# Mixture-of-experts block on one core: the last two experts' projections in another order on TensorE

## The chip, the cores and the metric

The kernel runs on one core of one Trainium2 chip. Its time is the device time in microseconds (us) of one execution. Three executions of the kernel before took 1551.17, 1551.02 and 1554.05 us; the median is 1551.17 us.

## The reference

A decoder block over 512 tokens of width 1024, in fp32: a mixer (differential attention and gated linear attention side by side), cross attention to 256 memory rows, and a mixture of 32 experts, each token going to 4. The change touches the experts alone, of which this is the core:

```
u = xb @ w_up[e] + b_up[e]
glu = jnp.minimum(u[:, :D_FF], SWIGLU_LIMIT)
lin = jnp.clip(u[:, D_FF:], -SWIGLU_LIMIT, SWIGLU_LIMIT)
act = glu * jax.nn.sigmoid(SWIGLU_ALPHA * glu) * (lin + 1.0)
return act @ w_down[e] + b_down[e]
```

The experts' outputs are weighted by their gates and added to the token's residual, and a last RMS norm with a gain gives the output. `w_up[e]` is 1024 x 2048 and `w_down[e]` 1024 x 1024, so an expert's weights are 12 MB and all of them 384 MB.

## The kernel before, in words

The program is written out by hand for each engine, with semaphores between them; nothing is reordered by a scheduler. The first third of the span is the mixer, the cross attention and the router. Then come 32 *runs*, one for each expert, in an order that the kernel finds from the experts' token counts. A run is *wide* (up to 96 tokens: 64 rows "A" and 32 rows "B") or *narrow* (A alone). Run 30 is wide, run 31, the last (`LAST`), is narrow.

**Weights.** SyncE (SP) issues every weight load as a chunk of 1 MB, 8 chunks of `w_up` and 4 of `w_down` a run, into a ring of 16 slots (`moe_slot`, spread over the tiles ring, arena, x_res and actT). Chunk n goes into slot n mod 16, and its issue waits until chunk n-16 is used (`chunk_used`, counted by TensorE). So the order of chunks in `next_chunks` has to be TensorE's order of use: up of run r+1, down of run r, up of run r+2, and so on, and at the end up 31, down 30, down 31.

**A run's steps.** GpSimd gathers the token rows by an indirect DMA; TensorE transposes them (`rows_T`). The up-projection (`up_first` for the first two chunks, `up_pair` for the rest) writes banks 0 to 2 of PSUM. VectorE and ScalarE make the SwiGLU of it (`swiglu`, `gates`). TensorE transposes the activations (`hidden_T`), ScalarE copies part A back (`hidden_out_A`) and VectorE part B (`hidden_out_B`). The down-projection (`down`) writes banks 3 and 4. ScalarE and VectorE scale the results by the gates (`results`, `results_B`). GpSimd adds them to the rows of `acc_rows` in HBM by indirect DMAs that add (`scatter`: one for A, one for B where the run is wide).

**The order on TensorE** is that of `iteration(r)`: up of r+1 with `hidden_T(r)` after its first two chunks, then down of r. While TensorE does down of r, VectorE and ScalarE do the SwiGLU of r+1.

**The end.** Run 31's results are not scattered. They stay in SBUF (`y_last`), and TensorE adds them to the tokens by a selection matrix (`pick31`, L1250). All others come from HBM: once the scatter of run 30 has landed (`all_added`), SP loads `acc_rows` back in four blocks of 128 tokens (`reload`, L606) into `x_fin`, which lies over two slots of the ring. Blocks 0 and 2 are summed by VectorE (`final_sum`, L2022), blocks 1 and 3 by TensorE through the identity (L1256). ScalarE forms the four means of squares one after another (L1282 to L1274), VectorE scales (L2030), SP writes out. A branch on each engine (`If(extra > 0)`) jumps over the code for experts with more tokens than a run holds; in this case there are none.

`awake(times, b)` multiplies the identity by itself into bank b; the result is not read.

Of the kernel before, what the change touches and what calls it, by code (L numbers as in the profile page):

```python
# [175 lines left out]
def decoder_block(nc, A, slots=SLOTS):  # L176
# [31 lines left out]
    with ExitStack() as ctx:  # L208
# [99 lines left out]
        actT_w = actT.rearrange("p k n -> p (k n)")  # L308
        hT_w = hT.rearrange("p b k n -> p (b k n)")
        memT_slot = arena[:, at_kx - 2560:at_kx - 512]  # L310
        x_fin = ring_flat[:, 0:2, :].rearrange("p s n -> p (s n)").rearrange("p (b n) -> p b n", b=NB)
        x_res_w = x_res.rearrange("p b n -> p (b n)")
        moe_slot = [ring_flat[:, q, :] for q in range(DENSE_RING, RING)]
        moe_slot += [bias_src[:, 0:2 * D], arena[:, at_gla - 4 * D:at_gla - 2 * D], memT_slot, arena[:, at_gla - 2 * D:at_gla]]
# [181 lines left out]
        slot_dense = [16 * len(range(s - DENSE_AT, DENSE, DENSE_RING)) if 0 <= s - DENSE_AT < DENSE_RING else 0  # L496
                      for s in range(MOE_RING)]
        MAIN = NE * PER_EXPERT
        EXTRA_SLOTS = (0, 1, 2, 3, 4, 5, 6, 7, 10, 11, 12, 13)

        def slot_of(q, o):
            return q.times(PER_EXPERT, o) % MOE_RING if q.main else EXTRA_SLOTS[o]
# [21 lines left out]
        def _(sp_):  # L524
# [46 lines left out]
            def next_chunks(e, up):  # L571
                for c in range(UP_CHUNKS if up else DOWN_CHUNKS):
                    n = issued[0]
                    issued[0] += 1
                    if n >= MOE_RING:
                        sp_.wait_ge(chunk_used, n - MOE_RING + 1)
                    elif n == DENSE_AT:
                        ready(sp_, group_jobs[("co", 0)])
                    elif n == DENSE_AT + 2:
                        ready(sp_, group_jobs[("co", 1)])  # L580
                    elif n == DENSE_AT + DENSE_RING:
                        ready(sp_, ("router", NB - 1))
                    elif n == DENSE_AT + DENSE_RING + 1:
                        sp_.wait_ge(rows_out, 16 * 2 * NB)
                    elif n == DENSE_AT + DENSE_RING + 2:
                        sp_.wait_ge(xgT_done, 1)
                    slot = n % MOE_RING
                    sp_.dma_start(moe_slot[slot], up_chunk(e, c) if up else down_chunk(e, c)).then_inc(chunk_in[slot], 16)  # L588
# [5 lines left out]
            e = 1  # L594
            for n in range(1, NE):
                later = None
                if n < LAST:
                    later = sp_.value_load(order_i[0:1, n + 1:n + 2], min_val=0, max_val=NE - 1)
                    next_chunks(later, True)
                next_chunks(e, False)  # L600
                e = later
            assert issued[0] == MAIN
            def reload(count):
# [196 lines left out]
        def _(pe):  # L800
# [53 lines left out]
            def index(r):  # L854

                pe.wait_ge(onehot_ready, r.times(1, 1))
                for b in range(NB):
                    mm = pe.matmul(bank[7][:, 0:5], onehot[:, b, 0:P], src_cur[:, b, :], start=(b == 0), stop=(b == NB - 1))
                if r.wide:
                    for b in range(NB):  # L860
                        mm = pe.matmul(bank[7][:, 8:13], onehot[:, b, P:2 * P], src_cur[:, b, :], start=(b == 0), stop=(b == NB - 1))
                mm.then_inc(idx_done, 1)

            def rows_T(r):

                pe.wait_ge(xg_in, r.times(16))
                if r.wide:
                    pe.wait_ge(xg_inB, r.wides(16, -16))
                for i in range(KT // 2):
                    t = pe.transpose(bank[5][:, P * i:P * i + P], xgA[:, P * i:P * i + P], ident[:, :])  # L870
                if r.wide:
                    for i in range(KT // 2):
                        t = pe.transpose(bank[6][:, 64 * i:64 * i + 64], xgB[0:64, P * i:P * i + P], ident[0:64, 0:64])
                t.then_inc(xgT_done, 1)
# [64 lines left out]
            def hidden_ready(r):  # L939
                pe.wait_ge(hTA_ready, r.times(1, 1))  # L940
                if r.wide:
                    pe.wait_ge(hTB_ready, r.wides())
# [264 lines left out]
            up_pair(Run(0), Run(0), 0, 3)  # L1207
            rows_T(Run(1))

            def iteration(r, more=True):  # L1210
                up_first(r + 1, r, UP_CHUNKS)
                hidden_T(r)
                if more:
                    pe.wait_ge(idx_ready, r.times(1, 2))
                    index(r + 2)
                for pair in range(1, KT // 2):
                    up_pair(r + 1, r, UP_CHUNKS, pair)
                if more:
                    hidden_ready(r)
                    rows_T(r + 2)  # L1220
                down(r, r, 2 * UP_CHUNKS)

            for n in range(LAST - 1):
                iteration(Run(n))
            iteration(Run(LAST - 1), more=False)
            pe.wait_ge(lists_ready, 2)
            extra = pe.value_load(ovf[0:1, 2 * MO:2 * MO + 1], min_val=0, max_val=MO)
            hidden_T(Run(LAST))
            down(Run(LAST), Run(LAST), UP_CHUNKS)
            with pe.If(extra > 0):  # L1230
                with pe.Fori(0, extra) as m:
# [29 lines left out]
        def _(a):  # L1261
# [178 lines left out]
            def rows_out_A(r):  # L1440
                a.wait_ge(xgT_done, r.times(1, 1))
                a.activation(xTA.rearrange("p i h g n -> p (i h g n)"), bank[5][:, :], ACT.Copy).then_inc(xTA_ready, 1)
# [24 lines left out]
                    a.activation(yB_odd[0:64, :], bank[4][64:128, :], ACT.Copy,  # L1467
                                 scale=gateB_tab[64:128, bass.ds(r.times(1), 1)]).then_inc(yB_odd_ready, 1)

            def iteration(r, more=True):  # L1470
                results(r + -1, r + -1, 2 * UP_CHUNKS)
                hidden_out_A(r)
                gates(r + 1)
                if more:
                    rows_out_A(r + 2)

            a.sem_inc(yA_ready, 1)
            rows_out_A(Run(1))
# [8 lines left out]
                    iteration(Run(LOOP_FROM + u, turn))  # L1487
            for n in range(LOOP_TO, LAST - 1):
                iteration(Run(n))
            iteration(Run(LAST - 1), more=False)  # L1490
            results(Run(LAST - 1), Run(LAST - 1), 2 * UP_CHUNKS)
            hidden_out_A(Run(LAST))
            a.wait_ge(lists_ready, 2)
            extra = a.value_load(ovf[0:1, 2 * MO:2 * MO + 1], min_val=0, max_val=MO)
# [20 lines left out]
        def _(v):  # L1515
# [338 lines left out]
            def select_down(col):  # L1854
                v.tensor_scalar(sel_down, ones[:, 0:WIDE], col, None, ALU.mult).then_inc(sel_down_ready, 1)

            def part_of_run(r):
                return part_run[:, bass.ds(r.times(1), 1)]
# [95 lines left out]
                own(v.tensor_copy(ovf[:, 2 * MO:2 * MO + 1], ovf_upto[:, NE - 1:NE]))  # L1954
                v.sem_inc(lists_ready, 1)

            def iteration(r, more=True, first=False, table=False):
                if not first:
                    select_up(r + 1, part_of_run(r + 1))
                if more:  # L1960
                    e = v.value_load(order_i[0:1, bass.ds(r.times(1, 2), 1)], min_val=0, max_val=NE - 1)
                    slots_of((r + 2).wide, e, 0)
                if not first:
                    results_B(r + -1, r + -1, 2 * UP_CHUNKS)
                select_down(part_of_run(r))
                hidden_out_B(r)
                if more:
                    rows_of(r + 2)
                if table:
                    overflow_table()  # L1970
                swiglu(r + 1, r, UP_CHUNKS, r + 2 if more else None)

            rows_out_B(Run(1))
            swiglu(Run(0), Run(0), 0, None)
# [9 lines left out]
            moe.base, moe.n = LOOP_TURNS * TURN_STEPS + ahead, 0  # L1984
            for n in range(LOOP_TO, LAST - 1):
                iteration(Run(n))
            iteration(Run(LAST - 1), more=False)
            v.wait_ge(pool_fills, 3)
            own(v.tensor_scalar(half_rows, half_rows, rowA_c, None, ALU.add))
            v.tensor_scalar(pick31, half_rows, idxA_tab[:, LAST:LAST + 1], None, ALU.is_equal).then_inc(pick_last, 1)  # L1990
            results_B(Run(LAST - 1), Run(LAST - 1), 2 * UP_CHUNKS)
            select_down(part_of_run(Run(LAST)))
            hidden_out_B(Run(LAST))
            extra = v.value_load(ovf[0:1, 2 * MO:2 * MO + 1], min_val=0, max_val=MO)
            results_B(Run(LAST), Run(LAST), UP_CHUNKS)
# [65 lines left out]
```

## Time and profile before

| | us |
|---|---|
| median of three executions | 1551.17 |
| the profiled execution | 1549.31 |
| span of the profile | 1547.5 |
| TensorE busy in the span | 1486.3 (96%) |
| share of the DMA engines taken by the weights' queue | 70.6% |

The span runs from the first instruction to the last, and 1.8 us of the profiled execution lie around it. TensorE is busy nearly all the time, and so are the DMA engines over the last two thirds, at about 410 GB/s; each of the two can be the one that the other waits for. The place to look at is the last 60 us, from down of run 29 on. A profile's line numbers are those of the kernel before; in the kernel after they are up to 12 higher.

### The profile page before, as it was taken

Reading aid. Unit: us, or ns where it says so; the run is one execution under the profiler, and the core shown is the slowest. Engines: PE = TensorE matmul, PEld = TensorE weight load, DVE = VectorE, ACT = ScalarE, POOL = GpSimd, SP = SyncE. Lnnn points to the kernel's source line nnn. Section 1 sums busy time; section 2 is a strip of 40 time slices with the busy share of each in tenths; the row PEclk is TensorE's granted clock in tenths of the full one; section 3 lists DMA queues with packets and bytes.
Section 4 is the critical chain, followed back from the end, with each engine's and each line's share of the span. In section 5 each row is a group of like instructions: output and inputs, shape, how many; then the busy total and the mean of one; then the engine's idle time right before and its main releaser. Section 6 shows DMA issues by size and latency. Waiting matters only on the chain.

```text
span 1547.5 us, 27496 instructions
## 1 busy us (share of the span) xinstructions
PE 1486.3 (96%) x10874; PEld 617.6 (40%) x10874; DVE 505.4 (33%) x1340; ACT 247.3 (16%) x556; POOL 174.9 (11%) x191
## 2 busy tenths in 40 slices
PE   9999999999999999998999999999999999999997
PEld 5444476545544444322333242333333334333332
DVE  3224345331124544313332232322223222242223
ACT  3023433311112110101010011010001100011002
POOL 1000000070000002010101111011110111101110
PEclk9999999999999999999999999999999999999999
DMA  6311041053144989999999999999999999999995
GB/s 249 109 54 55 1 163 55 1 177 115 60 158 164 356 340 406 410 407 410 409 415 407 405 403 408 416 409 410 410 405 417 411 413 414 404 416 413 409 409 211
DMA packets 87350, 468.36 MB, mean 303 GB/s; under 512 B 12174, under 2 KB 12274, under 8 KB 37984
## 3 DMA queue, kind: packets, MB, share of 16 engines
q1 hardware_dynamic: 76056, 443.73, 70.6%
q0 software_dynamic: 11104, 22.93, 5.6%
q8 instruction: 88, 1.44, 0.4%
q14 instruction: 30, 0.25, 0.1%
q10 hardware_dynamic: 72, 0.02, 0.0%
HBM read 454.46 MB, written 16.91 MB: 305 GB/s over the span
## 4 chain that ended last, share of the span: by engine, by line
PE 49%; SPq 30%; DMA 16%; issue 2%; DVE 2%; ACT 0%; DVEq 0%; POOL 0%; POOLq 0%; ACTq 0%
SPq L588 29%; PE banks L850 25%; PE banks L910 8%; DMA arena<-in_w_down 6%; PE banks L967 4%; DMA ring<-in_w_up 4%; PE banks L934 3%; DMA ring<-in_w_down 2%; DMA x_res<-in_w_up 2%; DMA arena<-in_w_up 2%; PE banks L977 1%; PE banks L1148 1%; PE banks L1131 1%; PE banks L1060 1%; PE banks L1018 1%
## 5 line engine op out<-in xcount | busy, mean ns | idle before, releaser
L850 PE MATMUL banks<-ring,actT 128*128 128x512 f32 x448 | 198.6, 594 | 1.0 <-DVEq L468 1.0
L910 PE MATMUL banks<-arena 128*32 128x512 f32 x1544 | 173.2, 594 | 3.8 <-DMA arena<-in_w_up 3.8
L1872 DVE TENSOR_SCALAR tokA<-banks 64x512 f32<-64x512 f32 x64 | 43.7, 683 | 380.6 <-PE banks L910 373.5
L910 PE MATMUL banks<-ring,arena 128*32 128x512 f32 x1344 | 149.2, 593 | 1.6 <-DMA ring<-in_w_up 1.6
L736 POOL DMA_INDIRECT arena<-h_rows,arena x31 | 32.9, 1062 | 818.6 <-DVE arena L1843 794.2
L850 PEld LDWEIGHTS banks<-ring,actT 128*128 128x128 f32 x448 | 83.0, 191 | 93.8 <-issue 91.4
L1447 ACT ACTIVATE tokA<-tokA 128x512 f32<-128x512 f32 x32 | 20.2, 631 | 482.4 <-DVE tokA L1872 482.4
L967 PE MATMUL banks<-ring,arena 128*32 128x512 f32 x768 | 93.3, 593 | 3.4 <-DMA ring<-in_w_down 3.3
L934 PE MATMUL banks<-ring,arena 128*32 128x512 f32 x656 | 82.5, 604 | 10.9 <-DMA ring<-in_w_up 10.9
L967 PE MATMUL banks<-arena 128*32 128x512 f32 x736 | 90.0, 593 | 2.7 <-DMA arena<-in_w_down 2.6
L910 PEld LDWEIGHTS banks<-arena 128*32 128x32 f32 x1544 | 47.9, 110 | 110.5 <-issue 100.1
L850 PE MATMUL banks<-actT,ring 128*128 128x512 f32 x192 | 83.5, 593 | 0.0
L910 PEld LDWEIGHTS banks<-ring,arena 128*32 128x32 f32 x1344 | 42.6, 110 | 97.6 <-issue 93.3
L910 PE MATMUL banks<-actT,arena 128*32 128x512 f32 x624 | 70.1, 593 | 0.2 <-DMA actT<-in_w_up 0.2
L934 PE MATMUL banks<-arena 128*32 128x512 f32 x480 | 61.5, 594 | 8.1 <-DMA arena<-in_w_up 8.1
L910 PE MATMUL banks<-x_res,arena 128*32 128x512 f32 x520 | 60.4, 593 | 2.8 <-DMA x_res<-in_w_up 2.8
L850 PE MATMUL banks<-ring,tokA 128*128 128x512 f32 x128 | 56.6, 595 | 0.0
L748 POOL DMA_INDIRECT acc_rows<-arena x31 | 49.8, 1605 | 46.0 <-ACT arena L1464 37.2
L850 PEld LDWEIGHTS banks<-actT,ring 128*128 128x128 f32 x192 | 36.3, 190 | 45.4 <-issue 45.3
L1464 ACT ACTIVATE arena<-banks,arena 128x512 f32<-128x512 f32 x31 | 21.3, 688 | 195.2 <-PE banks L967 195.2
L967 PEld LDWEIGHTS banks<-ring,arena 128*32 128x32 f32 x768 | 30.6, 109 | 50.3 <-issue 22.5
L967 PEld LDWEIGHTS banks<-arena 128*32 128x32 f32 x736 | 29.0, 109 | 47.7 <-issue 20.9
(377 smaller groups left out, 1683.9 us busy)
## 6 DMA issues: line engine op xcount, KB each, us to landing
arena<-in_w_up SPq DMA_DIRECT2D x98, 1024.0 KB
ring<-in_w_up SPq DMA_DIRECT2D x96, 1024.0 KB
ring<-in_w_down SPq DMA_DIRECT2D x48, 1024.0 KB
arena<-in_w_down SPq DMA_DIRECT2D x46, 1024.0 KB
x_res<-in_w_up SPq DMA_DIRECT2D x32, 1024.0 KB
actT<-in_w_up SPq DMA_DIRECT2D x30, 1024.0 KB
actT<-in_w_down SPq DMA_DIRECT2D x18, 1024.0 KB
x_res<-in_w_down SPq DMA_DIRECT2D x16, 1024.0 KB
```

The source lines that it names most:

```text
L588: sp_.dma_start(moe_slot[slot], up_chunk(e, c) if up else down_chunk(e, c)).then_inc(chunk_in[slot], 16)
L736: g.indirect_dma_start(out=xgA[:, :], out_offset=None, in_=h_rows, in_offset=bass.IndirectOffsetOnAxis(ap=idxA_next[:, :], axis=0), bounds ...
L748: g.indirect_dma_start(out=acc_rows, in_=yA[:, :], out_offset=bass.IndirectOffsetOnAxis(ap=idxA_cur[:, :], axis=0), in_offset=None, bounds ...
L850: mm = pe.matmul(o, lhsT, rhs, start=(k == 0), stop=(k == KT - 1))
L910: mm = pe.matmul(bank[g][32 * t:32 * t + 32, :], lhsT, w[:, 512 * t:512 * t + 512], start=False, stop=(k == KT - 1))
L934: mm = pe.matmul(bank[g][32 * t:32 * t + 32, :], lhsT, moe_slot[slot_of(q, o + k)][:, 512 * t:512 * t + 512], start=False, stop=False)
L967: mm = pe.matmul(bank[3][rr:rr + 32, :], hTA[:, k % 4, g, k // 4, :], w[:, 512 * t:512 * t + 512], start=False, stop=(k == KT - 1))
L977: mm = pe.matmul(bank[4][rr:rr + 32, :], hTB[:, k % 4, k // 4, :], w[:, 512 * t:512 * t + 512], start=(k == 1), stop=(k >= KT - 2))
L1018: t = pe.transpose(ps(s + (half,))[:, P * kk:P * kk + P], rows[:, b, P * k:P * k + P], ident[:, :])
L1447: a.activation(sigA, gluA, ACT.Sigmoid, scale=ALPHA).then_inc(sigA_ready, 1)
L1464: a.activation(y_last if r.n == LAST else yA, bank[3][:, :], ACT.Copy, scale=gateA_tab[:, bass.ds(r.times(1), 1)]).then_inc(yA_ready, 1)
L1872: v.tensor_scalar(gluA[64 * g:64 * g + 64, :], bank[g][0:64, :], LIMIT, None, ALU.min).then_inc(gluA_ready, 1)
```

## The change

TensorE does down of run 30 before up of run 31, not after it. SP issues the chunks in that order. ScalarE and VectorE take the results of run 30 before the SwiGLU of run 31, since that is when they come. The SwiGLU of run 31 then has no down-projection beside it, and TensorE does 18 products of the identity there, and 4 more while `hidden_out_A` runs. The reloaded sums `x_fin` now lie in ring[4] and ring[5] (slots 0 and 1, which hold the first chunks of down 30 in the new order) in place of ring[0] and ring[1] (slots 8 and 9). The slots for overflow experts move with them, and are not used here.

```
-        x_fin = ring_flat[:, 0:2, :].rearrange("p s n -> p (s n)").rearrange("p (b n) -> p b n", b=NB)
+        x_fin = ring_flat[:, DENSE_RING:RING, :].rearrange("p s n -> p (s n)").rearrange("p (b n) -> p b n", b=NB)
...
-        EXTRA_SLOTS = (0, 1, 2, 3, 4, 5, 6, 7, 10, 11, 12, 13)
+        EXTRA_SLOTS = tuple(range(2, 14))
...
                 later = None
+                if n == LAST - 1:
+                    next_chunks(e, False)
                 if n < LAST:
                     later = sp_.value_load(order_i[0:1, n + 1:n + 2], min_val=0, max_val=NE - 1)
                     next_chunks(later, True)
-                next_chunks(e, False)
+                if n != LAST - 1:
+                    next_chunks(e, False)
...
-            iteration(Run(LAST - 1), more=False)
+            rows_ready(Run(LAST))
+            hidden_T(Run(LAST - 1))
+            down(Run(LAST - 1), Run(LAST - 1), UP_CHUNKS)
+            up_first(Run(LAST), Run(LAST - 1), UP_CHUNKS + DOWN_CHUNKS)
+            for pair in range(1, KT // 2):
+                up_pair(Run(LAST), Run(LAST - 1), UP_CHUNKS + DOWN_CHUNKS, pair)
             pe.wait_ge(lists_ready, 2)
             extra = pe.value_load(ovf[0:1, 2 * MO:2 * MO + 1], min_val=0, max_val=MO)
+            awake(18, 7)
             hidden_T(Run(LAST))
+            awake(4, 7)
             down(Run(LAST), Run(LAST), UP_CHUNKS)
...
-            iteration(Run(LAST - 1), more=False)
-            results(Run(LAST - 1), Run(LAST - 1), 2 * UP_CHUNKS)
+            results(Run(LAST - 2), Run(LAST - 2), 2 * UP_CHUNKS)
+            hidden_out_A(Run(LAST - 1))
+            results(Run(LAST - 1), Run(LAST - 1), UP_CHUNKS)
+            gates(Run(LAST))
             hidden_out_A(Run(LAST))
...
-            iteration(Run(LAST - 1), more=False)
+            select_up(Run(LAST), part_of_run(Run(LAST)))
+            results_B(Run(LAST - 2), Run(LAST - 2), 2 * UP_CHUNKS)
+            select_down(part_of_run(Run(LAST - 1)))
+            hidden_out_B(Run(LAST - 1))
+            results_B(Run(LAST - 1), Run(LAST - 1), UP_CHUNKS)
+            select_down(part_of_run(Run(LAST)))
+            swiglu(Run(LAST), Run(LAST - 1), UP_CHUNKS + DOWN_CHUNKS, None)
             v.wait_ge(pool_fills, 3)
             own(v.tensor_scalar(half_rows, half_rows, rowA_c, None, ALU.add))
             v.tensor_scalar(pick31, half_rows, idxA_tab[:, LAST:LAST + 1], None, ALU.is_equal).then_inc(pick_last, 1)
-            results_B(Run(LAST - 1), Run(LAST - 1), 2 * UP_CHUNKS)
-            select_down(part_of_run(Run(LAST)))
             hidden_out_B(Run(LAST))
```

On TensorE, just behind down of run 29, before. L925 and L934 are the bias and the first two chunks of up 31, L882 and L886 `hidden_T(30)`, L910 the other six chunks of up 31, L953 and L958 the bias of down 30, L967 and L977 its parts A and B.

```order
L925 MATMUL banks<-arena 32x512 x4
L934 MATMUL banks<-ring,arena 32x512 x8
L925 MATMUL banks<-arena 32x512 x4
L934 MATMUL banks<-ring,arena 32x512 x8
L882 MATMUL banks<-ident,tokA 128x128 x4
L886 MATMUL banks<-ident,tokA 128x64 x4
L910 MATMUL banks<-arena 32x512 x40
L910 MATMUL banks<-x_res,arena 32x512 x8
L953 MATMUL banks<-arena 32x512 x4
L958 MATMUL banks<-arena 32x512 x2
L967 MATMUL banks<-ring,arena 32x512 x8
L977 MATMUL banks<-ring,arena 32x512 x4
```

The same place now (the lines are 3 higher: L885 and L889 are `hidden_T(30)`, L956 to L980 down 30):

```order
L885 MATMUL banks<-ident,tokA 128x128 x4
L889 MATMUL banks<-ident,tokA 128x64 x4
L956 MATMUL banks<-arena 32x512 x4
L961 MATMUL banks<-arena 32x512 x2
L970 MATMUL banks<-ring,arena 32x512 x8
L980 MATMUL banks<-ring,arena 32x512 x4
L970 MATMUL banks<-ring,arena 32x512 x8
L980 MATMUL banks<-ring,arena 32x512 x4
L970 MATMUL banks<-arena 32x512 x8
L980 MATMUL banks<-arena 32x512 x4
```

Between `hidden_T(30)` and down 30 there were six chunks of up 31; now there is nothing.

On TensorE, ahead of the last down-projection, before. The first two rows are the end of down 30, L882 is `hidden_T(31)`, the rest down 31.

```order
L967 MATMUL banks<-ring,arena 32x512 x8
L977 MATMUL banks<-ring,arena 32x512 x4
L1227 TENSOR_LOAD ovf
L1227 ISA x2
L882 MATMUL banks<-ident,tokA 128x128 x4
L953 MATMUL banks<-arena 32x512 x4
L967 MATMUL banks<-arena 32x512 x8
```

The same place now. The first row is the end of up 31, L986 the products of the identity.

```order
L913 MATMUL banks<-ring,arena 32x512 x32
L1233 TENSOR_LOAD ovf
L1233 ISA x2
L986 MATMUL banks<-ident 128x128 x18
L885 MATMUL banks<-ident,tokA 128x128 x4
L986 MATMUL banks<-ident 128x128 x4
L956 MATMUL banks<-arena 32x512 x4
L970 MATMUL banks<-arena 32x512 x8
```

Up 31 now stands directly ahead of the transposes that need its SwiGLU; down 30 stood between them.

## Rows read from the trace of the kernel before

**Rows 1.** The page: its span, and the granted TensorE clock over 40 slices.

```profile
span 1547.5 us, 27496 instructions
...
PEclk9999999999999999999999999999999999999999
```

**Rows 2.** Chain that ended last, from 1519: start, us, what.

```profile
1523.60 5.43 DMA acc_rows<-arena
...
1530.56 7.31 DMA ring<-acc_rows
...
1537.89 1.30 DVE ring L2022 x2
```

**Rows 3.** TensorE's timeline: start, us, line, tiles, count [idle before <-releaser].

```profile
1481.73 0.40 PE L953 MATMUL banks<-arena 128*32 128x512 bf16 x4
...
1492.26 0.59 PE L925 MATMUL banks<-arena 128*32 128x512 bf16 x3
...
1496.43 0.66 PE L882 MATMUL banks<-ident,tokA 128*128 128x128 f32 x4
...
1503.01 1.93 PE L910 MATMUL banks<-arena 128*32 128x512 f32 x16 [0.24 <-DMA arena<-in_w_up]
...
1507.99 1.92 PE L910 MATMUL banks<-x_res,arena 128*32 128x512 f32 x16 [0.56 <-DMA x_res<-in_w_up]
...
1522.90 0.40 PE L953 MATMUL banks<-arena 128*32 128x512 bf16 x4 [1.36 <-ACT arena L1454]
...
1531.77 3.70 PE L1250 MATMUL banks<-aT 64*128 64x512 f32 x16 [1.61 <-ACT aT L1464]
1535.92 1.98 PE L1256 MATMUL banks<-ring,ident 128*128 128x512 f32 x4 [0.45 <-DMA ring<-acc_rows]
```

**Rows 4.** Timeline of TensorE's weight loads: three that waited for a chunk.

```profile
1459.53 0.16 PEld L934 LDWEIGHTS banks<-arena 128*32 128x32 f32 x8 [2.32 <-DMA arena<-in_w_up]
...
1517.83 0.13 PEld L967 LDWEIGHTS banks<-ring,arena 128*32 128x32 f32 x4 [0.36 <-DMA ring<-in_w_down]
...
1528.10 0.30 PEld L967 LDWEIGHTS banks<-actT,arena 128*32 128x32 f32 x8 [0.56 <-DMA actT<-in_w_down]
```

**Rows 5.** VectorE's timeline: copies of run 30, SwiGLU of run 31, the last scaling.

```profile
1494.11 0.45 DVE L1855 TENSOR_SCALAR arena<-ones,kd_tok 128x64 bf16<-128x64 f32 x1
1497.52 0.43 DVE L1897 COPY arena<-banks 128x256 f32<-128x256 f32 x1 [2.96 <-PE banks L886]
1509.98 0.68 DVE L1872 TENSOR_SCALAR tokA<-banks 64x512 f32<-64x512 f32 x1 [12.03 <-PE banks L910]
...
1513.98 1.12 DVE L1883 TENSOR_TENSOR tokA<-tokA 128x512 f32<-128x512 f32 x1
...
1542.92 1.28 DVE L2030 SCALAR_TENSOR_TENSOR ring<-banks,small,abuf 128x1024 f32<-128x1024 f32 x1
```

**Rows 6.** ScalarE's timeline: `hidden_out_A(30)`, results of 31, squares of block 1.

```profile
1497.13 0.60 ACT L1454 ACTIVATE arena<-banks 128x512 f32<-128x512 f32 x1 [3.72 <-PE banks L882]
...
1530.23 0.69 ACT L1464 ACTIVATE aT<-banks,arena 128x512 f32<-128x512 f32 x1 [7.90 <-PE banks L967]
...
1537.94 1.02 ACT L1282 ACTIVATE gsc<-banks 128x1024 bf16<-128x1024 f32 x1 [1.84 <-PE banks L1256]
```

**Rows 7.** GpSimd's timeline: DMAs that share the engines with the weights.

```profile
1467.41 1.07 POOL L736 DMA_INDIRECT arena<-h_rows,arena  x1 [27.05 <-DVE arena L1843]
...
1480.58 0.62 POOL L783 DMA_DIRECT2D abuf<-in_norm_final_g  x1 [1.05 <-issue]
...
1495.37 1.44 POOL L755 DMA_INDIRECT acc_rows<-arena  x1 [0.30 <-issue]
```

**Rows 8.** TensorE's timeline: products of the identity, two records each.

```profile
1.61 3.74 PE L983 MATMUL banks<-ident 128*128 128x128 f32 x16 [1.61 <-POOL ident L638]
...
543.03 2.05 PE L983 MATMUL banks<-ident 128*128 128x128 f32 x16 [0.69 <-ACT arena L1442]
```

**Rows 9.** TensorE's branch L1230: ns min/median/max, first and last start.

```profile
L1230 PEldq COMPARE_BRANCH  x1: 3425/3425/3425, 1528.2 to 1528.2; - x1
```

More of the change, by code:

```diff
@@ L1208, in _, with iteration @@
             rows_T(Run(1))
-            def iteration(r, more=True):
+            def iteration(r):
                 up_first(r + 1, r, UP_CHUNKS)
                 hidden_T(r)
-                if more:
-                    pe.wait_ge(idx_ready, r.times(1, 2))
-                    index(r + 2)
+                pe.wait_ge(idx_ready, r.times(1, 2))
+                index(r + 2)
                 for pair in range(1, KT // 2):
                     up_pair(r + 1, r, UP_CHUNKS, pair)
-                if more:
-                    hidden_ready(r)
-                    rows_T(r + 2)
+                hidden_ready(r)
+                rows_T(r + 2)
                 down(r, r, 2 * UP_CHUNKS)
@@ L1468, in results, with iteration @@
                                  scale=gateB_tab[64:128, bass.ds(r.times(1), 1)]).then_inc(yB_odd_ready, 1)
-            def iteration(r, more=True):
+            def iteration(r):
                 results(r + -1, r + -1, 2 * UP_CHUNKS)
@@ L1473, in iteration @@
                 gates(r + 1)
-                if more:
-                    rows_out_A(r + 2)
+                rows_out_A(r + 2)
             a.sem_inc(yA_ready, 1)
@@ L1955, in overflow_table, with iteration @@
                 v.sem_inc(lists_ready, 1)
-            def iteration(r, more=True, first=False, table=False):
+            def iteration(r, first=False, table=False):
                 if not first:
                     select_up(r + 1, part_of_run(r + 1))
-                if more:
-                    e = v.value_load(order_i[0:1, bass.ds(r.times(1, 2), 1)], min_val=0, max_val=NE - 1)
-                    slots_of((r + 2).wide, e, 0)
+                e = v.value_load(order_i[0:1, bass.ds(r.times(1, 2), 1)], min_val=0, max_val=NE - 1)
+                slots_of((r + 2).wide, e, 0)
                 if not first:
@@ L1966, in iteration @@
                 hidden_out_B(r)
-                if more:
-                    rows_of(r + 2)
+                rows_of(r + 2)
                 if table:
                     overflow_table()
-                swiglu(r + 1, r, UP_CHUNKS, r + 2 if more else None)
+                swiglu(r + 1, r, UP_CHUNKS, r + 2)
             rows_out_B(Run(1))
```

## Prediction

> **What bounds the kernel now.** The page comes first: a span of 1547.5 us with TensorE's granted clock at 9 tenths or more, that is at its upper level of 2.4 GHz, in all 40 slices [rows 1]. The change lies in the last 60 us, so the next view is the chain that ended last. The reader is to see there that it runs through HBM: scatter of run 30 for 5.43 us, reload for 7.31 us, then VectorE's sums from 1537.89 [rows 2]. By this view alone the change takes about 13 us out of the chain. But the chain follows one thread, and what ran just behind it decides the worth. So TensorE's timeline is read next, and its weight loads, for what each waits for.
>
> They show that the stream of weights sets the pace up to the last down-projection. Count the last 16 chunks as positions 1 to 16. TensorE waits for positions 6, 7 and 8 at 1503.01, about 1505.5 and 1507.99 [rows 3], for position 12 at 1517.83 and for position 16 at 1528.10 [rows 4]. From position 6 to 12 that is 14.82 us, 2.47 us a chunk, whichever weights a chunk holds. SP's order changes, the number of bytes doesn't. Each of these chunks waits for the use of one 16 places earlier, the last of them for the end of down 29, which comes before the changed place. So position n lands in the new order when it lands now, but for what else is put on the DMA engines.
>
> **The change part by part.**
>
> *Down 30, first.* Down 29 ends at 1492.26 [rows 3]. Then come the transposes of run 30, whose inputs are there. Now their copies hide beside up 31; in the new order nothing stands between. VectorE is at other work until 1494.56 (1494.11 + 0.45), then copies part B in 0.43 us [rows 5]: down 30 starts at about 1495.05. TensorE loses some 1.7 us, after a transposition of 1.1. Down of a wide run takes 10.53 us (L953 at 1481.73 to 1492.26, [rows 3]). It ends at 1505.6; positions 1 to 4 are long there.
>
> *Up 31.* Its first two chunks take 3.9 us (1492.26 to 1496.43 [rows 3], less 0.3 for the weight load of the transposes), each of the other six 1.72 (1.92 less 0.2 of pipeline end, [rows 3]): 14.2 us. TensorE alone would reach the eighth chunk at 1518.1. That chunk is position 12, at 1517.83. Both are due at once, so anything that delays the stream counts.
>
> *The scatter of run 30 moves into the stream.* Now its second DMA starts at 1523.60 [rows 2], where only the last chunks are still in flight. In the new order down 30's results are ready near 1506 and its two DMAs run beside positions 7 to 12. What such DMAs cost is read from a stretch that has them: from the wait at 1459.53 [rows 4] to that at 1503.01 [rows 3] 16 chunks landed in 43.48 us, 3.96 more than 16 x 2.47. GpSimd issued in it four indirect DMAs (the first at 1467.41, the last at 1495.37) and 0.5 MB of gains at 1480.58 [rows 7]. The gains take 0.5 x 2.47 = 1.24 us; 2.72 us are left, 0.68 for each indirect DMA. Two of them: 1.36 us. Bounds: 0, if the scatter fits into gaps of the engines, and 2.72. I take 1.36. Position 12 then lands at 1519.2, and up 31 ends with its last chunk of 1.92 at 1521.1.
>
> The Trainium skill has a rule that speaks against the change here: by "DMA: Bandwidth & Descriptors", "Queues, rings and completion order", each DMA engine goes round-robin between its queues' rows, a packet at a time. So a scatter on GpSimd's queue would take its turns from the weights and would not wait behind them. The 3.96 us agree with that. By bytes alone (128 and 64 rows of 2 KB, 0.39 MB at 2.47 us a MB) the rule would make it 0.97 us, and the sum below 0.4 less.
>
> *The SwiGLU of run 31, bare.* From VectorE's first read at 1509.98 to its last product at 1515.10 (1513.98 + 1.12) it takes 5.12 us [rows 5]. Now down 30 covers all of it. In the new order hidden_T(31) starts at 1521.15 + 5.12 = 1526.3. The 18 products cost nothing if they fit: 16 records took 2.05 us when TensorE had been at work before [rows 8], so 36 take 4.6, under 5.12. Without that cover each microsecond over goes onto the path.
>
> *hidden_T(31) and its copy.* Transposes start, copy 0.70 later (1496.43 [rows 3] to 1497.13), copy 0.60 long [rows 6]: 1.3 us. The four products behind the transposes (1.0 us by the same row, starting 0.6 in) end 0.3 later: 1.6. Down 31 starts at 1527.95.
>
> *Down 31.* From its bias at 1522.90 [rows 3] to the copy of its results at 1530.23 [rows 6] it takes 7.33 us. Positions 13 to 16 are there by 1530 at the latest (1528.10 + 1.36), ahead of use. The copy starts at 1535.3: **5.05 us later** than now. That is the price.
>
> *What comes back.* First, TensorE's branch. It is reached at 1528.2, when the last chunk lets the sequencer go on, takes 3.43 us [rows 9], and ends at 1531.6; L1250 starts at 1531.77, though the copy it needs is over at 1530.92 [rows 3, 6]. In the new order the sequencer is held by no late chunk and reaches the branch earlier against its matmuls: L1250 starts with the copy's end, **0.75 us** back. Bounds 0 (the branch waits for the last matmul) and 0.8.
>
> The skill, "Runtime: NRT & Kernel Launch", "Instruction fetch mechanics", says that a taken branch out of the loaded pages waits for a DMA fetch of its target. 3.43 us would be such a wait, beside the start of the reload; with the DMA engines quiet it could be shorter, which is the same 0.75 us by another cause.
>
> Second, the reload. Its chunks queue behind the last weights and land by about 1535, 4 us ahead of need. Now TensorE waits 0.45 us for block 1 (1535.92) and its weight load a little longer [rows 3]; from there the three remaining squares on ScalarE run one behind the other, 1537.94 [rows 6] to the last scaling at 1542.92 [rows 5]. That chain of 5 us stays. Only the start of it moves up: **0.6 us** (0.45 to 0.7). The 7.31 us of reload in the chain were hidden, all but this, behind down 31 and L1250.
>
> *Sum.* 5.05 - 0.75 - 0.6 = **+3.7 us**. Against the profiled execution's own 1549.31 us (1547.5 of span and 1.8 around it) that is 1553.0; the median of the runs shown is 1.86 higher, and on it the same sum gives **1554.9 us**, 0.24% more. What is late next is TensorE's last 16 us: SwiGLU, transposition, down 31.
>
> **The rivals.**
>
> *The scatter costs the stream nothing.* Then up 31 ends at 1520.0, the copy is 3.95 us later, the sum +2.6: 1553.8, within 0.2% of now. For it: the engines that are done early with their share have room. Against: the 3.96 us above, and position 16, 0.4 us later than 1517.83 + 4 x 2.47, just where the scatter of run 30 runs now.
>
> *The weights end both orders (not slower).* If the end is set by when the last chunk lands, the new waits fall into time in which TensorE waits for weights anyway, and only the gains count: -0.75 - 0.6, or 1549.8. It decides if TensorE now stands idle for weights by about as much as the change adds. For it: a wait for weights as late as 1528.10 [rows 4]. Against: TensorE's own idle time for weights between 1497 and 1530 is 0.24 and twice 0.56 to 0.57 us, with 1.36 more for the copy of run 31 [rows 3]; that is 2.7, where the change adds about 8 (1.7 + 5.1 + 1.6). The wait at 1528.10 is one of a weight load that runs ahead, not of a matmul.
>
> *The products run at half pace.* At the kernel's start 16 records took 3.74 us, at 543.03, behind other matmuls, 2.05 [rows 8]. If the 18 came at the slow pace they would take 8.4 us, 3.3 more than the SwiGLU: +7.0, or 1558.2. Against: up 31 runs right ahead of them, and no slice of the page shows a lower clock [rows 1]. The skill's "TensorE: Matmul & The Clock Gate", "The HAM clock gate", has an idle TensorE put back to 1.2 GHz and a busy one at 2.4; by that rule the products do their work, and the trace, whose waits here are under 2.5 us, agrees as far as it goes.
>
> *It doesn't do what it says*: the scatter is early, but the reload still late. SP issues it behind the last weights, and it needs run 30's scatter landed, near 1518. I see nothing that would hold it, and give this no chance of its own.
>
> **How the numbers follow.** The forecast, +3.7 (from +3.1 up, with the scatter's cost between 0.7 and 2.7 and the branch's gain perhaps missing, up to +5.8): 0.51. Scatter for nothing: 0.26. The weights end both: 0.13. Half pace: 0.10. The first alone gives 1554.3 to 1557.0. The range for 8 in 10 takes in the second case whole and leaves out half pace and most of the third: 1551.8 to 1557.2, with the spread of the runs shown (1551.0 to 1554.1) in mind. A measurement of this kernel tells 0.2%, 3.1 us, from no change. Slower by more than that: 0.45 of the forecast's 0.51 and half pace, 0.55. Within 0.2%: the rest of the forecast, the second case, and a third of the third, 0.36. Faster: 0.09.
>
> **What the changed profile would show.** Down 30 (L970, L980) from about 1495 to 1505.6; the scatter of run 30 near 1506 to 1510 in place of 1521.7; TensorE's wait for the last chunk of up 31 at 1519 or so; VectorE's first read of run 31 at 1521, 11 us later than now; a hole in TensorE's useful work of 6.8 us with the products in it; L1250 within 0.2 us of the end of its copy; no wait for the reload at L1256. The prediction is wrong if up 31 ends before 1519.5, if the weights land in another rhythm, or if the tail behind L1250 shrinks by more than 1 us.

## The result and the profile after

The median went from 1551.2 us (20 runs, 1549.2 to 1554.1) to 1554.1 us (20 runs, 1553.0 to 1557.6): a ratio of 1.0019, interval 1.0012 to 1.0026, or +2.9 us. The forecast was 1554.9 us, +3.7. The new order is slower, by about the 0.2% that was set as the bound to "no change"; on which side of that bound it lies the interval doesn't tell, so the 0.55 that the forecast gave to "slower by more" is not borne out.

The profiled execution took 1553.76 us, 4.45 more than that of before. Not all of it is the change. The results of run 29, taken ahead of the changed place, already start 1.30 us later (1493.22, before 1491.92), and 0.85 of that is there at the results of the very first run (579.39, before 578.54). Executions of one kernel differ like this. So the two traces are compared in the **stretch** from the start of run 29's results (the start mark) to the start of the last scaling [rows 5]: 51.00 us before (1491.92 to 1542.92), 54.47 after (1493.22 to 1547.69), **+3.47**. A second trace of the kernel before had 50.61, which would make it +3.86.

The span after is 1552.0 us. The page's clock row has a 9 in all 40 slices, as in [rows 1]. A slice is 39 us long, though, and its digit a mean, so a short fall of the clock doesn't show in it; both traces have one among the experts (see the end of "Why the prediction was right"). Over the whole stretch the windows give 1.00 in both. The chain of the kernel after (start, us, what):

```profile
1491.49 28.86 DMA ring<-in_w_up
...
1520.39 1.97 PE banks L913 x16
...
1526.39 1.06 DVE tokA L1892
...
1527.50 0.66 PE banks L885 x4
...
1529.38 6.92 PE banks L970 x64
...
1537.16 3.70 PE banks L1258 x16
```

Scatter and reload, 13 us of the chain in [rows 2], are gone. In their place stand the last chunk of up 31, the bare SwiGLU, transposition, and a down-projection with no wait in it: the chain that ran just behind before, now 5 us later. TensorE's timeline of the kernel after, against [rows 3], shows where:

```profile
1493.87 0.66 PE L885 MATMUL banks<-ident,tokA 128*128 128x128 f32 x4
...
1496.08 0.40 PE L956 MATMUL banks<-arena 128*32 128x512 bf16 x4 [1.16 <-DVE arena L1906]
...
1506.61 0.58 PE L928 MATMUL banks<-arena 128*32 128x512 bf16 x3
...
1520.39 1.92 PE L913 MATMUL banks<-ring,arena 128*32 128x512 f32 x16 [0.50 <-DMA ring<-in_w_up]
1522.25 4.29 PE L986 MATMUL banks<-ident 128*128 128x128 f32 x36
1527.50 0.66 PE L885 MATMUL banks<-ident,tokA 128*128 128x128 f32 x4 [0.97 <-DVE tokA L1892]
...
1528.98 0.40 PE L956 MATMUL banks<-arena 128*32 128x512 bf16 x4
...
1537.16 3.70 PE L1258 MATMUL banks<-aT 64*128 64x512 f32 x16 [0.91 <-ACT aT L1472]
1540.79 3.70 PE L1264 MATMUL banks<-ring,ident 128*128 128x512 f32 x8
```

The eighth chunk of up 31 is waited for at 1520.39; the products of the identity fit, with 0.97 us to spare; L1264 has no wait for the reload. On GpSimd, SP and ScalarE of the kernel after stand the moved scatter, the moved reload, and the copies that answer to [rows 6]:

```profile
1509.93 1.43 POOL L758 DMA_INDIRECT acc_rows<-arena  x1 [0.30 <-issue]
```

```profile
1518.64 2.20 SPq L609 DMA_DIRECT2D ring<-acc_rows  x4
```

```profile
1493.22 0.69 ACT L1472 ACTIVATE arena<-banks,arena 128x512 f32<-128x512 f32 x1 [6.30 <-PE banks L970]
...
1536.32 0.69 ACT L1472 ACTIVATE aT<-banks,arena 128x512 f32<-128x512 f32 x1 [7.53 <-PE banks L970]
...
1542.81 1.02 ACT L1290 ACTIVATE gsc<-banks 128x1024 bf16<-128x1024 f32 x1 [1.33 <-PE banks L1264]
```

VectorE's last scaling, and the branch on TensorE [rows 9]:

```profile
1547.69 1.28 DVE L2041 SCALAR_TENSOR_TENSOR ring<-banks,small,abuf 128x1024 f32<-128x1024 f32 x1 [0.28 <-ACT small L1282]
```

```profile
L1238 PEldq COMPARE_BRANCH  x1: 3469/3469/3469, 1533.5 to 1533.5; - x1
```

### The profile page after: what moved, and what is told of

Same layout as the page of the kernel before. It is cut to its first block, busy times and chain, and to the rows that moved or that the text cites. A ratio compares the mean times of both kernels' runs of the same rounds, so it can differ in the third digit from the quotient of the medians.

```text
span 1552.0 us, 27584 instructions
## 1 busy us (share of the span) xinstructions
PE 1491.1 (96%) x10918; PEld 627.1 (40%) x10918; DVE 506.4 (33%) x1340; ACT 247.5 (16%) x556; POOL 175.0 (11%) x191
## 4 chain that ended last, share of the span: by engine, by line
PE 50%; SPq 27%; DMA 18%; issue 2%; DVE 2%; ACT 1%; POOL 0%; DVEq 0%; POOLq 0%; ACTq 0%
SPq L588 27%; PE banks L853 25%; PE banks L913 8%; DMA ring<-in_w_up 7%; DMA ring<-in_w_down 6%; PE banks L970 4%; DMA arena<-in_w_up 4%; PE banks L937 3%; PE banks L980 1%; PE banks L1151 1%; PE banks L1134 1%; PE banks L1063 1%; PE banks L1021 1%; PE banks L986 1%; PE banks L1078 1%
```

## The experiments

All stretches run as defined above. Ratios are to the kernel before, in rounds shared with it.

| kernel | stretch, us (from, to) | median, us (runs) | ratio [95%] |
|---|---|---|---|
| before | 51.00 (1491.92, 1542.92) | | |
| before, second trace | 50.61 (1492.30, 1542.91) | | |
| after | 54.47 (1493.22, 1547.69) | 1554.1 (20) | 1.0019 [1.0012, 1.0026] |
| e1, no products | 55.91 (1493.12, 1549.03) | 1555.85 (5) | 1.0036 [1.0022, 1.0049] |
| e6, 36 products | 57.33 (1492.85, 1550.18) | 1557.36 (5) | 1.0045 [1.0032, 1.0059] |
| e2, no SwiGLU of run 31 | 51.22 (1491.99, 1543.21) | 1553.57 (9) | 1.0020 [1.0009, 1.0030] |
| e2, second trace | 53.95 (1495.09, 1549.04) | | |
| e3, no scatter of run 30 | 53.36 (1492.70, 1546.06) | 1553.37 (11) | 1.0014 [1.0005, 1.0024] |
| e4, before, early reload | 50.52 (1492.10, 1542.62) | 1553.2 (11) | 1.0012 [1.0003, 1.0021] |
| e4, second trace | 48.82 (1494.50, 1543.32) | | |
| e5, before, fall through | 49.85 (1492.58, 1542.43) | 1551.61 (11) | 1.0005 [0.9996, 1.0014] |
| e5, second trace | 51.80 (1492.89, 1544.69) | | |
| e7, after, fall through | 54.45 (1493.82, 1548.27) | 1554.33 (11) | 1.0023 [1.0014, 1.0032] |

**e1: the kernel after without its products of the identity.**

```
-            awake(18, 7)
             hidden_T(Run(LAST))
-            awake(4, 7)
             down(Run(LAST), Run(LAST), UP_CHUNKS)
```

> The changed kernel without its 22 products of the identity. Theory A (they do nothing for the path): L885 waits for VectorE and L956 for ScalarE as before, down 31 starts some 0.2 us earlier (0.1 to 0.3, what the 4 products overshoot), the rest the same: 0.2 us under the changed kernel, +2.7 us on the kernel before. Theory B (TensorE stands idle for 5 us and is granted 1.2 GHz after it): down 31, 7.3 us long now, and part of the sums behind it run at half pace, +3 to +8 us on the changed kernel, and the granted clock falls below 1.00 between 1525 and 1545.

TensorE's timeline of e1, and below it the windows of e1 (stretch, us, busy us and instructions of PE, PEld, DVE, ACT, POOL, then granted clock, DMA share, GB/s):

```profile
1527.42 1.11 PE L885 MATMUL banks<-ident,tokA 128*128 128x128 f32 x4 [5.18 <-DVE tokA L1890]
1529.22 0.62 PE L956 MATMUL banks<-arena 128*32 128x512 bf16 x4 [0.69 <-ACT arena L1460]
1529.62 2.82 PE L970 MATMUL banks<-arena 128*32 128x512 f32 x16
```

```profile
1522.00:1524.00 2.00, 0.24 (x4) 0.00 (x0) 1.48 (x3) 0.00 (x0) 0.00 (x0) 1.00 1.01 399
1524.00:1526.00 2.00, 0.00 (x0) 0.00 (x0) 1.69 (x3) 0.63 (x1) 0.00 (x0) 0.67 0.80 328
1526.00:1528.00 2.00, 0.58 (x3) 0.58 (x4) 1.93 (x4) 0.00 (x0) 0.00 (x0) 0.50 0.29 123
...
1530.00:1532.00 2.00, 2.00 (x16) 0.50 (x12) 0.00 (x0) 0.00 (x0) 0.00 (x0) 0.63 0.26 107
```

TensorE idles 5.18 us; the clock goes to its lower level (0.50, 1.2 GHz) before the transposes come, and is up again only in the window from 1532 on. Until then the transposes take 1.11 us for 0.66, the first chunk of down 31 2.82 for 1.89. In the kernel after the clock reads 1.00 in each of these windows, for one:

```profile
1524.00:1526.00 2.00, 2.00 (x20) 2.00 (x19) 1.69 (x3) 0.63 (x1) 0.00 (x0) 1.00 0.98 404
```

The stretch grows by 1.44 us. So the products pay, by less than the 3 to 8 us expected: the clock was back after the first chunk of down 31.

**e6: the kernel after with 36 products in place of 18.**

```
-            awake(18, 7)
+            awake(36, 7)
```

> The changed kernel with 36 products of the identity in place of 18. They take 8.6 us (36 records took 4.29 in the changed kernel), 3.4 us more than the SwiGLU. Theory A (the wait for the SwiGLU is the path, with nothing behind it that could take up more): +3.4 us on the changed kernel, +6.3 on the kernel before. Theory B (weights or the reload end the kernel, TensorE has slack): under +1 us on the changed kernel.

TensorE's timeline of e6:

```profile
1521.91 8.30 PE L986 MATMUL banks<-ident 128*128 128x128 f32 x72
1530.05 0.60 PE L885 MATMUL banks<-ident,tokA 128*128 128x128 f32 x4
```

Now the products outlast the SwiGLU (the last piece of it starts at 1526.05 and takes 1.07) and hold back the transposes. The stretch grows by 2.86 us (3.4 were expected, from products of 8.6 us in place of 8.30). So TensorE's wait for the SwiGLU is on the path: of the 4.01 us that the products grew by, 0.97 went into the wait that the kernel after still has, and 2.86 of the other 3.04 into the stretch.

**e2: the kernel after without the SwiGLU of run 31**, and without the 18 products; the last expert's activations are then those of run 30.

```
-            awake(18, 7)
...
-            gates(Run(LAST))
...
-            swiglu(Run(LAST), Run(LAST - 1), UP_CHUNKS + DOWN_CHUNKS, None)
+            v.sem_inc(up_free, 3)
+            v.sem_inc(actA_ready, 1)
```

> The changed kernel without the SwiGLU of run 31 (run 31's down-projection takes run 30's activations; its results are not the reference's) and without the 18 products. Theory A (the bare SwiGLU is the price): TensorE goes from up 31 straight to the transposes, 5.1 us earlier; then the last weight chunk, landing near 1529.5, holds the end of down 31, so that 3.5 to 5.1 us are gained on the changed kernel: 1.5 us under the kernel before (0.6 to 2.2 under). Theory B (the price is the delayed stream of weights, or the copies of run 30): less than 1.5 us gained, still slower than the kernel before.

TensorE's timeline of e2:

```profile
1526.62 1.92 PE L970 MATMUL banks<-actT,arena 128*32 128x512 f32 x16 [0.24 <-DMA actT<-in_w_down]
1529.05 1.93 PE L970 MATMUL banks<-actT,arena 128*32 128x512 f32 x16 [0.51 <-DMA actT<-in_w_down]
1532.68 3.70 PE L1257 MATMUL banks<-aT 64*128 64x512 f32 x16 [1.71 <-ACT aT L1471]
```

In this trace the bare SwiGLU accounts for 3.25 of the 3.47 us: without it the stretch is 51.22, somewhat less of a gain than the 3.5 us or more expected. It is not below before: TensorE's matmuls now wait for the last two chunks of weights (1526.62 and 1529.05), and its branch is uncovered again (L1257 starts 1.64 us behind the start of the copy, 1531.04). The timed median is still 1.0020, against that. A second trace was taken for it:

> The changed kernel without the SwiGLU of run 31 once more, for a second trace (its results are not the reference's). Theory A: from the results of run 29 to the last scaling 51.2 us again (50.9 to 51.5), a longer time shows ahead of that. Theory B: the stretch itself is 2 us longer or more, and the last weights land later in it.

```profile
1530.50 1.92 PE L970 MATMUL banks<-actT,arena 128*32 128x512 f32 x16 [0.53 <-DMA actT<-in_w_down]
1532.91 1.92 PE L970 MATMUL banks<-actT,arena 128*32 128x512 f32 x16 [0.49 <-DMA actT<-in_w_down]
1536.81 5.40 PE L1257 MATMUL banks<-aT 64*128 64x512 f32 x16 [1.97 <-issue]
```

In this TensorE timeline of the second trace the same kernel has a stretch of 53.95. Against the start mark the last chunk came 0.76 us later, L1257 started another 0.27 later, and it took 5.40 us in place of 3.70: together the 2.73 us. A window shows why L1257 was slow (columns as for e1):

```profile
1538.00:1540.00 2.00, 2.00 (x8) 1.10 (x6) 1.36 (x3) 0.36 (x1) 0.00 (x0) 0.50 0.00 0
```

The clock stood at 0.50 between 1538 and 1540, while L1257 ran, behind waits of 0.53, 0.49 and 1.97 us. This execution had been 2.17 us late at the results of the first run (580.87, 578.70 in the first trace): 0.65 us from a gather that landed later (TensorE's transposes at 542.14, 541.49 in the first), most of the rest from the clock, which read 0.57 and 0.58 from 544 to 548 (16 products of the identity took 3.40 us, 2.05 in the first). So e2's gain holds in one trace of two, and the median doesn't bear it out.

**e3: the kernel after without the scatter of run 30**, whose rows are then missing in the sums.

```
-            scatter(Run(LAST - 1))
+            g.wait_ge(cur_ready, LAST)
+            g.wait_ge(yA_ready, LAST + 1)
+            g.wait_ge(yB_ready, Run(LAST - 1).wides(1, 1))
+            g.sem_inc(cur_free, 1)
```

> The changed kernel without the scatter of run 30 (its results are left out of the output); the reload waits for run 30's results all the same. Theory A (the scatter takes 1.4 us from the stream of weights ahead of up 31's last chunk): the last chunk of up 31 starts 1.0 to 1.2 us earlier against the end of down 29 (26.5 us after it in place of 27.6), TensorE no longer waits for weights there, and the time is 1.1 us under the changed kernel. Theory B (it fits into gaps): TensorE's waits of 0.24 and 0.50 us stay, time the same within 0.3 us.

TensorE's timeline of e3:

```profile
1515.53 5.10 PE L916 MATMUL banks<-ring,arena 128*32 128x512 f32 x44
1520.56 4.29 PE L989 MATMUL banks<-ident 128*128 128x128 f32 x36
1525.82 0.66 PE L888 MATMUL banks<-ident,tokA 128*128 128x128 f32 x4 [0.97 <-DVE tokA L1895]
```

Both waits for the last chunks of up 31 are gone, and the stretch is 1.11 us shorter. So the scatter holds the stream up by that or more: how long the chunk now lies there before TensorE comes to it, the timeline doesn't show. The medians (1553.4, after 1554.1) point the same way, but their intervals overlap. The edit also lets SP issue the reload at 1508.45, 10 us earlier; TensorE waits for the reload in neither kernel.

**e4: the kernel before with an early reload.** SP reloads the normalized tokens that the experts start from, without waiting for the scatter of run 30; the experts' sums but the last are left out of the output.

```
-                sp_.wait_ge(all_added, count)
+                sp_.wait_ge(chunk_used, MAIN - 6)
+                rows = h_full if count == 1 else acc_full
```

> The kernel before, its reload reading the normalized rows in HBM in place of the accumulated ones (the experts' sums are left out of the output), so that it needn't wait for the scatter of run 30 and is issued behind the last weights once the first two chunks of down 30 are used. Theory A (all but 0.6 us of the reload lies beside down 31 and the first sums): TensorE no longer waits 0.45 us at L1256, and the time falls by 0.6 us (0.4 to 0.8). Theory B (the chain of waits as it reads: scatter and reload end the kernel): it falls by several us, up to 12.

TensorE's timeline of e4:

```profile
1532.09 3.70 PE L1254 MATMUL banks<-aT 64*128 64x512 f32 x16 [1.73 <-ACT aT L1468]
1535.73 3.70 PE L1260 MATMUL banks<-ring,ident 128*128 128x512 f32 x8
```

The whole of the chain's last 13 us [rows 2], scatter and reload, is taken out, and the stretch is 0.48 us under that of before (0.09 under its second trace). So nearly all of the chain's 13 us lay beside other work. The median didn't move down; a second trace was taken:

> The kernel before with the early reload once more, for a second trace of it (the experts' sums are left out of the output). Its eleven executions lay between 1548.78 and 1555.83 us, and the one with the trace was the shortest. Theory A (what scatters lies ahead of the changed place): from the results of run 29 to the last scaling it takes 50.5 us again (50.2 to 50.8), whatever the whole time is, and a longer time shows ahead of the results of run 29. Theory B (the early reload itself costs in some executions): the stretch is 2 us longer or more.

Here the results of run 29 came at 1494.50, 2.40 us later than in e4, yet the last scaling started at 1543.32, only 0.70 later. At the results of run 28 the two traces lay 0.70 apart as well (1457.53 and 1456.83). What came between stands in TensorE's timeline, the first trace above and the second below it, and in a window of the second:

```profile
1460.80 1.90 PE L938 MATMUL banks<-arena 128*32 128x512 f32 x16
```

```profile
1460.41 1.64 PE L938 MATMUL banks<-arena 128*32 128x512 f32 x8 [1.42 <-DMA arena<-in_w_up]
...
1462.23 2.88 PE L938 MATMUL banks<-arena 128*32 128x512 f32 x16
```

```profile
1462.00:1464.00 2.00, 2.00 (x20) 0.52 (x14) 0.00 (x0) 0.00 (x0) 0.00 (x0) 0.50 0.99 414
```

The clock fell to its lower level there, which cost 1.70 us up to the results of run 29. Behind run 29's results three waits for chunks of weights, 1.40 us in the first trace, are gone: the stream had gone on, and TensorE caught up with it. The stretch of 48.82 is a late start mark, not a gain.

**e5: the kernel before, where TensorE's usual path falls through the branch.** The last products stand in a block for `extra < 1` ahead of the overflow code, and again inside that.

```
+            with pe.If(extra < 1):
+                last_products()
             with pe.If(extra > 0):
...
+                last_products()
```

> The kernel before, with TensorE's last products placed so that the case without overflow experts runs straight on into them and jumps over the overflow code only behind them (the products stand twice in the program; all of the computation is there). Theory A (the jump of 3.43 us holds L1250 back by 0.75 us): L1250 starts 0.1 us behind the end of the copy of run 31's results, and as much as the reload allows comes off the end: the reload's block 1 still holds L1256, so 0 to 0.3 us of time. Theory B (the jump waits for the last matmul, not for its code): L1250 starts 0.8 us behind the copy as now.

The branch in e5, and TensorE's timeline:

```profile
L1245 PEldq COMPARE_BRANCH  x1: 89/89/89, 1528.9 to 1528.9; - x1
```

```profile
1531.76 3.70 PE L1236 MATMUL banks<-aT 64*128 64x512 f32 x16 [0.90 <-ACT aT L1468]
1535.39 1.98 PE L1242 MATMUL banks<-ring,ident 128*128 128x512 f32 x4
1538.65 1.98 PE L1242 MATMUL banks<-ring,ident 128*128 128x512 f32 x4 [1.28 <-DMA ring<-acc_rows]
```

The branch takes 89 ns in place of 3425, and L1236 starts 0.84 us behind the start of its copy (1530.92), not 1.54. The wait for block 1 of the reload is gone, and block 3 is waited for till 1538.65, 8.79 us behind SP's first issue at 1529.86 (before: 9.99 us). So this trace's stretch is 1.15 us shorter than that of before, more than the branch can give. The median is that of before within its interval. Two more traces ask how steady the reload is:

> The kernel before with TensorE's last products ahead of the jump, once more, for a second trace. The first showed the reload landing some 1 us sooner behind its issue than in the kernel before, which nobody had expected. Theory A (the code that the jump fetches comes over the same DMA engines and held the reload up): block 3 lands 8.8 us behind the first issue again, the stretch from the results of run 29 to the last scaling 49.9 us (49.6 to 50.2). Theory B (chance): nearer to the 10.0 and 51.0 us of the kernel before.

> The kernel before itself once more, for a second trace. From the results of run 29 to the last scaling 51.0 us again (50.7 to 51.3), and block 3 of the reload 10.0 us behind its first issue, if what the first trace shows there belongs to the kernel; nearer to 8.8 and 49.9 us if the landing of the reload varies by itself.

TensorE's timeline of the second trace of e5, then of the second of the kernel before:

```profile
1540.92 1.98 PE L1242 MATMUL banks<-ring,ident 128*128 128x512 f32 x4 [2.60 <-DMA ring<-acc_rows]
```

```profile
1532.25 3.70 PE L1250 MATMUL banks<-aT 64*128 64x512 f32 x16 [1.73 <-ACT aT L1464]
...
1538.48 1.98 PE L1256 MATMUL banks<-ring,ident 128*128 128x512 f32 x4 [0.49 <-DMA ring<-acc_rows]
```

In e5's second trace the block came 10.27 us behind the issue (1530.65), in the kernel before 8.98 (1529.50). So the reload varies by more than a microsecond by itself, and what the branch gives back it can take.

**e7: the kernel after with e5's edit.**

> The changed kernel with TensorE's last products placed in the same way. Its L1258 starts 0.15 us behind the copy already, so by theory A (the jump is hidden there) nothing changes: within 0.2 us of the changed kernel, +2.9 us on the kernel before. Theory B (the jump still costs): 0.5 us or more off the changed kernel.

TensorE's timeline of e7:

```profile
1537.73 3.70 PE L1244 MATMUL banks<-aT 64*128 64x512 f32 x16 [0.91 <-ACT aT L1476]
```

0.83 us behind the start of its copy (1536.90), as in the kernel after (0.84): there the branch is hidden, and taking it out gives nothing. As a near copy of the kernel after it also shows the stretch again: 54.45. None of these kernels is faster than before.

## Why the prediction was right

Its times stand on the trace of before; those of after have 1.30 us taken off, to meet it at the results of run 29.

- *Down 30, first*: start predicted at 1495.05, measured 1494.78; 10.53 us long as predicted.
- *Scatter in the stream*: the last chunk of up 31 predicted at 1519.2, measured 1519.09. The term was 1.36 us; e3 measures 1.11 us or more. That is one trace, and its bound lies little above the 0.97 that the scatter came to by its bytes, so between 0.97 and 1.36 the runs don't decide. The rival that it costs nothing falls.
- *SwiGLU, bare*: transposes predicted at 1526.3, measured 1526.20. The 36 records took 4.29 us (predicted 4.6). e6 shows the step itself: products beyond it are paid nearly in full. The rival of half pace falls with the clock at 1.00. One ground given against it was wrong, though: that no slice of [rows 1] shows a lower clock doesn't mean that there was none (see below).
- *Transposition and copy*: 1.65 predicted (1526.3 to 1527.95), 1.48 measured (1527.50 to 1528.98). *Down 31*: 7.33 predicted, 7.34 measured. The copy comes 4.79 us later, where 5.05 were predicted: 0.10 less by the start of the transposes, 0.17 less by them and the copy.
- *Branch*: 0.75 predicted, 0.70 measured (1.54 to 0.84 behind the start of the copy). e5 takes the branch away and gets the same 0.84, e7 gets nothing more: the cause is shown.
- *Reload*: 0.6 predicted, 0.52 measured (the squares of block 1 start 5.65 us behind L1258, before 6.17). e4 has 0.1 to 0.5.
- Not predicted: 0.10 in the squares (4.98 to 4.88 from there to the last scaling) and 0.32 from the last scaling to the end of the execution (1.30 + 3.47 - 4.45).

4.79 - 0.70 - 0.52 - 0.10 = 3.47, the stretch's difference; with the last 0.32 it is +3.15, beside a predicted +3.7 and a timed +2.9. The terms that were off are the copy's delay (too large by 0.26) and the end (0.32, given as nothing). Against the second trace of before the same sum is 4.82 - 0.83 - 0.13 = 3.86: squares (4.88) and end (4.30) are there as in the kernel after, so what wasn't predicted belongs to the first trace and not to the change. The copy's delay and the branch come out alike against both traces; the reload's 0.6 doesn't, since the landing of the reload varies (see e5), and its size stays open between 0.13 and 0.52. The rival that the weights end both orders was wrong for these kernels, yet e2 comes near it: without the SwiGLU, TensorE waits for the last weights. That the reload might still be late was no risk: SP issued it at 1518.64.

The second reading of the branch, that it would be shorter with quiet DMA engines, falls. In the kernel after it took 3.47 us while the engines were at a share of 0.12, as this window (1532 to 1536, columns as above) has it; before it took 3.43 at the start of the reload.

```profile
1532.00:1536.00 4.00, 4.00 (x40) 0.97 (x32) 0.00 (x0) 0.00 (x0) 0.00 (x0) 1.00 0.12 43
```

The Trainium skill, "Runtime: NRT & Kernel Launch", "Instruction fetch mechanics", has a taken branch out of the loaded pages wait for a DMA fetch. The 3.4 us taken beside the 0.09 us not taken agree with it; that traffic of the other queues changes the wait, no run here shows.

What stays open in part is the scatter of whole executions. The medians of e2 and e4 lie 0.20% and 0.12% above before, though the stretches of their first traces are equal or shorter. Some of it is the clock, as e2's second trace shows. The forecast read [rows 1] as the upper level throughout; the windows of the same trace have a fall among the experts:

```profile
976.00:978.00 2.00, 2.00 (x20) 0.52 (x14) 0.00 (x0) 0.00 (x0) 0.00 (x0) 0.51 0.99 414
```

Ten of the thirteen traces have one to four such falls ahead of the last 60 us; the second trace of before has none. Over whole executions, 47 of the kernel before have their mean clock on record: of the 17 at 0.997 or less 10 took over 1552 us, of the 30 at 0.998 or more 1 did. The three of e4 at 0.998 or more took 1548.8 to 1549.9 us, its other eight 1551.2 to 1555.8. At 0.998 or more, nine executions of the kernel after have a median of 1553.9 us and the 30 of before 1550.4, which is +3.5 and fits the two stretches. A low mean clock doesn't decide the time (e4's second trace, at 0.994, took 1549.37), and part of the delay is there at the first run's results (0.85 us in the kernel after); for that no cause was found, nor for the clock falling in one execution and not in another. So of effects under about 2 us here the stretch is better evidence than the median, and that only where a second trace agrees and the start mark itself isn't late, as it is in e4's second trace.

## What to carry to other kernels

A chain of waits of 13 us can be worth half a microsecond: before removing it, look at what runs just behind it, and here that was the stream of weights and TensorE. An order that keeps an engine's waits covered by work of another unit (down 30 over the SwiGLU of run 31) shouldn't be given up for a transfer that is itself covered. If a wait on TensorE can't be avoided, products that fit into it keep the clock at its upper level, worth 1.44 us here; they must take less time than the wait. And a page's row of clock digits is a mean over long slices: whether the clock fell is read from short windows.

## What was not expected of the hardware

- A taken branch on TensorE took 3.4 to 3.6 us in each of the thirteen traces, one that is not taken 0.09 us (e5, e7). Whether it counts depends on what is still queued on the engine: all hidden in the kernel after, 0.70 us exposed before.
- In e1, after 5.18 us without work the clock was at 1.2 GHz and stayed there into down 31; the cost was 1.44 us. In e2's second trace it fell behind waits of 0.53, 0.49 and 1.97 us, with a chunk's matmuls after each of the first two; in the first trace waits of 0.24, 0.51 and 1.71 us left L1257 at its usual 3.70 us. In e4 both traces wait 0.34 and 1.42 us for the first chunks of up 30 (before 1461): in one the clock fell, in the other not. The Trainium skill, "TensorE: Matmul & The Clock Gate", "The HAM clock gate", says an idle TensorE is put back to 1.2 GHz; the traces agree, and show the fall behind waits as short as these in one execution and not in another.
- Block 3 of the reload landed 8.8 to 10.3 us after SP's first issue in four traces of two kernels (before 9.99 and 8.98, e5 8.79 and 10.27).
- In e4's second trace the fall of the clock made the results of run 29 1.70 us late and the last scaling not at all: the waits for chunks of weights behind it took it up.
